# Pooling products split around the next score, and the pooling map multiplied into the output weights

**Trace summary.** How to read it: one execution, slowest core, us unless ns; L and a number is a source line. 1 busy time by engine, 2 the same in 40 slices (tenths; PEclk the granted TensorE clock), 3 DMA queues, 4 the chain that set the end, 5 groups by cost and what they waited for, 6 DMA issues and landing times.

```text
span 2176.6 us, 35163 instructions; the slowest of 8 cores (2167.7 to 2176.6 us)
## 1 busy us (share of the span) xinstructions
PE 2026.0 (93%) x12112; PEld 966.0 (44%) x12112; DVE 1416.7 (65%) x1723; ACT 1096.2 (50%) x1389; POOL 816.1 (37%) x741
## 2 busy tenths in 40 slices
PE   1889999999998999999999899999999899999997
PEld 0454444444444444444444444444444444444443
DVE  0475877247786787626777588743768758772677
ACT  1574744024578565304477675420447857540346
POOL 2132454114363355402454345520335435540233
PEclk9899999999999999999999999999999999999998
DMA  9891265636262045644614124464523412323303
GB/s 196 159 155 32 39 98 94 103 65 109 37 100 40 3 78 93 109 80 80 105 28 80 35 40 76 84 122 78 89 57 55 69 21 40 56 50 60 58 1 116
DMA packets 53180, 162.86 MB, mean 75 GB/s; under 512 B 25360, under 2 KB 30608, under 8 KB 38160
## 3 DMA queue, kind: packets, MB, share of 16 engines
q0 software_dynamic: 25040, 145.80, 39.1%
q1 hardware_dynamic: 27968, 14.82, 2.9%
HBM read 286.98 MB, written 8.39 MB: 136 GB/s over the span
## 4 chain that ended last, share of the span: by engine, by line
PE 72%; DVE 10%; issue 7%; ACT 6%; DMA 3%; POOL 2%; DVEq 0%; ACTq 0%; POOLq 0%
PE ps L499 41%; PE ps L689 11%; PE ps L670 10%; PE ps L563 2%; PE ps L611 2%; DMA ring<-w_q 2%; DVE xT L1087 2%; DVE U L1147 1%; ACT hT L868 1%; DVE xT L1105 1%; PE ps L582 1%; DMA ring<-w_dna 1%; DVE U L994 1%; PE ps L638 1%; PE ps L490 1%
## 5 line engine op out<-in xcount | busy, mean ns | idle before, releaser
L499 PE MATMUL ps<-hT,ring 128*128 128x512 bf16 x3168 | 700.7, 380 | 13.4 <-ACT hT L750 8.0
L904 ACT ACTIVATE U<-ps,vecs 128x1024 f32<-128x1024 f32 (+1 forms) x352 | 338.1, 988 | 713.7 <-PE ps L689 426.1
L384 POOL TENSOR_TENSOR U<-U 128x1024 bf16<-128x1024 f32 (+1 forms) x176 | 319.6, 1816 | 545.9 <-ACT U L909 545.3
L1147 DVE SCALAR_TENSOR_TENSOR U<-ps,vecs,U 128x1023 f32<-128x1023 f32 (+1 forms) x352 | 356.3, 1012 | 194.4 <-ACT U L904 194.3
L499 PEld LDWEIGHTS ps<-hT,ring 128*128 128x128 bf16 x3168 | 309.2, 98 | 389.4 <-issue 21.5
L1149 DVE SCALAR_TENSOR_TENSOR U<-ps,vecs,U 128x1023 f32<-128x1023 f32 (+1 forms) x352 | 357.5, 1016 | 37.4 <-DVE U L1147 0.9
L670 PE MATMUL ps<-U,ring 128*128 128x512 bf16 x1536 | 361.9, 380 | 1.3 <-issue 1.3
L689 PE MATMUL ps<-hT,ring 128*128 128x512 bf16 x1408 | 316.2, 379 | 6.2 <-DVE U L1149 3.5
L499 PE MATMUL ps<-U,ring 128*128 128x512 bf16 x1344 | 291.2, 379 | 1.8 <-DMA ring<-w_dna 1.8
L670 PEld LDWEIGHTS ps<-U,ring 128*128 128x128 bf16 x1536 | 150.3, 98 | 180.2 <-issue 4.1
L400 POOL TENSOR_TENSOR U<-xT 128x512 bf16<-128x512 f32 x96 | 122.1, 1273 | 255.2 <-DVE xT L1087 255.1
(11 more groups left out here) (92 smaller groups left out, 1584.1 us busy)
## 6 DMA issues: line engine op xcount, KB each, us to landing
ring<-w_mod POOLq DMA_DIRECT2D x48, 1024.0 KB, 10.4
ring<-w_up POOLq DMA_DIRECT2D x44, 1024.0 KB, 14.1
ring<-w_dna POOLq DMA_DIRECT2D x16, 896.0 KB, 9.9
ring<-w_out POOLq DMA_DIRECT2D x8, 1024.0 KB, 11.6
ring<-w_dnb POOLq DMA_DIRECT2D x8, 1024.0 KB, 10.2
y<-xT SPq DMA_DIRECT2D x24, 256.0 KB, 2.1
ring<-w_q POOLq DMA_DIRECT2D x4, 1024.0 KB, 11.0
xT<-x_in POOLq DMA_DIRECT2D x8, 512.0 KB, 36.6
```

Of the source, the lines that this page charges most:

```text
L384: e.tensor_tensor(out=mT[:, j % HALF, c0:c0 + n], in0=a_buf[:, 0:n], in1=g_buf[:, 0:n], op=ALU.mult).then_inc(S['gated'].sem, S['gated'].d ...
L499: ins = e.matmul(ps[:, 2 * s + h, :], lhs(k), rhs(k, c0 + h * 512, c0 + (h + 1) * 512), start=k == 0, stop=k == k_n - 1)
L904: e.activation(buf[:, 0:w], src, AF.Identity, bias=vecs[:, cbc + ch:cbc + ch + 1], scale=vecs[:, cwc + ch:cwc + ch + 1]).then_inc(S['ida'] ...
L1147: e.scalar_tensor_tensor(out=tv[:, :, 1:L], in0=sv[:, :, 0:L - 1], scalar=vecs[:, c_0:c_0 + 1], in1=tv[:, :, 1:L], op0=ALU.mult, op1=ALU.a ...
```

**Timings so far.**

| what | value |
|---|---|
| time, median of 3 runs | 2180.69 us (2176.21 to 2433.82) |
| time of the profiled execution | 2179.07 us |
| its span on the slowest core | 2176.6 us |
| PE (TensorE) busy | 2026.0 us, 93% |
| DVE (VectorE) busy | 1416.7 us, 65% |
| ACT (ScalarE) busy | 1096.2 us, 50% |
| POOL (GpSimd) busy | 816.1 us, 37% |
| matmuls of scores (L563) | 111.2 us, idle before them 17.5 us |
| matmuls of values (L582) | 75.1 us, idle before them 23.6 us |
| pooling products (L611) | 93.0 us, idle before them 0.9 us |
| pooling map (L623) | 17.0 us, idle before them 5.9 us |

**Task.**

```python
DEPTH = 4; POOL_WINDOWS = (2, 4, 8, 16)   # D_MODEL 1024, 8 query heads, 2 key heads, head_dim 64
def _pool_mixer(p, w_pool, pool_scale):
    ...
    mean = total / (end - start).astype(jnp.float32)[None, :, :, None]   # total: windowed sums of p
    d = (mean - pf).astype(p.dtype)
    y = jnp.einsum('btgc,gcd->btgd', d, w_pool).reshape(B, T, POOL_W)
    return y * pool_scale

def _trunk_layer(...):
    sh1, sc1, g1, sh2, sc2, g2 = mods
    h = x * (1.0 + sc1) + sh1
    q, k, v, p = _project(h, w_in)
    attn = attend(q, k, v)
    pool = _pool_mixer(p, w_pool, pool_scale)
    mix = jnp.concatenate([attn, pool], axis=-1) @ w_out
    x = _layer_norm(DEEPNORM_ALPHA * x + g1 * mix, ln1_g, ln1_b)
    h = x * (1.0 + sc2) + sh2
    ff = _conv_ffn(h, w_up, conv_w, conv_b, w_down)
    x = _layer_norm(DEEPNORM_ALPHA * x + g2 * ff, ln2_g, ln2_b)
    return x, k, v
```

**Patch.** Each pooling product is computed in two halves: its first four matmuls (k = 0 to 3) at the end of step n, behind the values of that step, and the other four in step n + 1 between the score and the values. The steps n are now 1, 4, 6, 8, 10, 12, 14, 19, 24, 29, 34, 39 and, from 4 on, all but 12 are steps in which the values of a query block end. The pooling map is no longer applied to the tokens. Instead GpSimd scales the transposed map by the channel scales at unit 30 (`wps`), TensorE multiplies it into the pooling half of the output weights at steps 41, 43, 45 and 47, two groups at a time, and ScalarE copies 128x1024 of the product back over that half of the ring's buffer. The output projection reads the centred means `dT` themselves and waits for the last fold. The host hands the map over with its two inner axes exchanged. The events `pmap` and `poolT` are replaced by `wps`, `fold` and `folded`.

```diff
--- before.py
+++ after.py
@@ -77,9 +77,10 @@
 STEPS = NU + LAG + 3
 
 
-PP_STEPS = (1, 4, 6, 8, 10, 12, 14, 17, 19, 22, 24, 29)
-PP_AT = {n: (i // 3, 'SSP'[i % 3], i % 3 % 2) for i, n in enumerate(PP_STEPS)}
-SUM_AT, PM_AT = {}, {}
+PP_STEPS = (1, 4, 6, 8, 10, 12, 14, 19, 24, 29, 34, 39)
+PP_UNITS = [(g, 'SSP'[i], i % 2) for g in range(4) for i in range(3)]
+PP_AT = {n + 1: PP_UNITS[i] for i, n in enumerate(PP_STEPS)}
+SUM_AT = {}
 t = 0
 for g in range(4):
     for sg in 'SP':
@@ -87,7 +88,7 @@
         for i in range(g + 2):
             SUM_AT[t] = (g, sg, i)
             t += 1
-        PM_AT[t + 2] = (g, sg)
+FOLD_AT = {41 + 2 * i: (i // 2, i % 2) for i in range(4)}
 MOD0_AT = {3 + 4 * i: 4 + i for i in range(8)}
 
 
@@ -185,9 +186,10 @@
         modsT = [sb("modsT%d" % i, [128, 2, 48], F32) for i in range(2)]
         coef = sb("coef", [128, 2, 8, 2, 8], F32)
         ring = [sb("ring%d" % i, [128, 4096], BF16) for i in range(NS)]
-        wpool = [sb("wpool%d" % i, [128, 4, 128], BF16) for i in range(2)]
+        wpool = sb("wpool", [128, 4, 128], F32)
+        wps = sb("wps", [128, 4, 128], BF16)
         kz = [sb("kz%d" % i, [128, 1792], BF16) for i in range(2)]
-        UW = 18220
+        UW = 17452
         U = sb("U", [128, UW], F32)
         ps = st.enter_context(nc.psum_tensor("ps", [128, 8, 512], F32))
         cur = [0]
@@ -204,11 +206,10 @@
             return v
 
         qT = carve(3072, BF16, (4, NTOK))
-        poolT = carve(3072, BF16, (4, NTOK))
+        dT = carve(3072, BF16, (4, NTOK))
         p32a = {'S': carve(1040, F32), 'P': carve(544, F32)}
         sA = carve(1040, F32)
         sB = carve(1040, F32)
-        dTt = {'P': carve(256, BF16), 'S': carve(512, BF16)}
         qs = [sA, carve(1040, F32)]
         t1 = sB
         p32 = [p32a, {'S': carve(1040, F32), 'P': carve(544, F32)}]
@@ -337,9 +338,9 @@
 
             def layer_loads(l):
 
-                if l > 1:
-                    e.wait_ge(S['pmap'].sem, S['pmap'].at((l - 2, 3, 'P')))
-                e.dma_start(out=wpool[l % 2][:].rearrange("p a b -> p (a b)"), in_=w_pool[l]).then_inc(S['wpld'].sem, S['wpld'].did(l, 16))
+                if l > 0:
+                    e.wait_ge(S['wps'].sem, S['wps'].at((l - 1, 3)))
+                e.dma_start(out=wpool[:].rearrange("p a b -> p (a b)"), in_=w_pool[l]).then_inc(S['wpld'].sem, S['wpld'].did(l, 16))
                 if l > 0:
                     e.wait_ge(S['pv'].sem, S['pv'].at((l - 1, NU - 1)))
                 else:
@@ -365,6 +366,13 @@
 
             def masks(l):
                 for n, (qb, kb, m, first, last) in enumerate(AUNITS):
+                    if n == 30:
+                        e.wait_ge(S['wpld'].sem, S['wpld'].at(l))
+                        if l > 0:
+                            e.wait_ge(S['fold'].sem, S['fold'].at((l - 1, 1, 1)))
+                        for g in range(4):
+                            col = V_PSC + l * 4 + g
+                            e.tensor_scalar(out=wps[:, g, :], in0=wpool[:, g, :], scalar1=vecs[:, col:col + 1], scalar2=None, op0=ALU.mult).then_inc(S['wps'].sem, S['wps'].did((l, g)))
                     if m is not None:
                         sign = 1 if m == 'lo' else -1
                         pt = PT[n % 4].rearrange("p (a b) -> p a b", a=8)
@@ -585,15 +593,29 @@
 
             def stage_b(l):
                 wp = v3(ring[rings.of(('p', l))[0]], 8)
-                spare = 0
+                busy = 7
+
+                def pooled(unit, ks):
+                    g, sg, h = unit
+                    c0 = SEG[sg][0] + 512 * h
+                    for k in ks:
+                        ins = e.matmul(ps[:, busy, :], wp[:, k, g * 128:(g + 1) * 128], hT[:, k, c0:c0 + 512], start=k == 0, stop=k == 7)
+                    return ins
+
                 for n in range(STEPS if l == 0 else NU + LAG):
                     if n < NU:
                         score(l, n)
+                    if n in PP_AT:
+                        g, sg, h = PP_AT[n]
+                        pooled(PP_AT[n], range(4, 8)).then_inc(S['pp'].sem, S['pp'].did((l, g, sg, h)))
+                        if n == max(PP_AT):
+                            rings.ended(('p', l), ('pp', (l, g, sg, h)))
+                            passed[('p', l)] = (l, 0, n)
                     if 0 <= n - LAG < NU:
                         values(l, n - LAG)
                     if l == 0 and n in TURN_AT:
                         qb = TURN_AT[n]
-                        bk, spare = 6 + spare, 1 - spare
+                        bk = 13 - busy
                         claim(('turn', l, qb), [bk])
                         e.wait_ge(S['normd'].sem, S['normd'].at((l, qb)))
                         if n == min(TURN_AT) and l == 0:
@@ -601,29 +623,21 @@
                         for c in range(4):
                             ins = e.matmul(ps[:, bk, c * 128:(c + 1) * 128], o_tok[qb % 4][:, c * 128:(c + 1) * 128], identb[:], start=c == 0, stop=c == 3, skip_group_check=True)
                         ins.then_inc(S['turn'].sem, S['turn'].did((l, qb)))
-                    if n in PP_AT:
-                        g, sg, h = PP_AT[n]
-                        bk, spare = 6 + spare, 1 - spare
+                    if n + 1 in PP_AT:
                         weights(('p', l))
-                        claim(('pp', l, g, sg, h), [bk])
-                        c0 = SEG[sg][0] + 512 * h
-                        for k in range(8):
-                            ins = e.matmul(ps[:, bk, :], wp[:, k, g * 128:(g + 1) * 128], hT[:, k, c0:c0 + 512], start=k == 0, stop=k == 7)
-                        ins.then_inc(S['pp'].sem, S['pp'].did((l, g, sg, h)))
-                        if n == max(PP_AT):
-                            rings.ended(('p', l), ('pp', (l, g, sg, h)))
-                            passed[('p', l)] = (l, 0, n)
-                    if n in PM_AT:
-                        g, sg = PM_AT[n]
-                        e.wait_ge(S['wpld'].sem, S['wpld'].at(l))
-                        for h in range(SEG[sg][1] // 512):
-                            bk, spare = 6 + spare, 1 - spare
-                            claim(('pm', l, g, sg, h), [bk])
-                            e.wait_ge(S['dT'].sem, S['dT'].at((l, g, sg)))
-                            e.matmul(ps[:, bk, :], wpool[l % 2][:, g, :], dTt[sg][:, h * 512:(h + 1) * 512], start=True, stop=True).then_inc(S['pmap'].sem, S['pmap'].did((l, g, sg, h)))
-                        S['pmap'].table[(l, g, sg)] = S['pmap'].n
+                        busy = 13 - busy
+                        claim(('pp', l) + PP_AT[n + 1], [busy])
+                        pooled(PP_AT[n + 1], range(4))
+                    if n in FOLD_AT:
+                        i, pair = FOLD_AT[n]
+                        wo = v3(weights(('out', l, i)), 8)
+                        claim(('fold', l, i, pair), [6, 7])
+                        for g in (2 * pair, 2 * pair + 1):
+                            e.wait_ge(S['wps'].sem, S['wps'].at((l, g)))
+                            ins = e.matmul(ps[:, 6 + g % 2, :], wps[:, g, :], wo[:, 4 + g, :], start=True, stop=True)
+                        ins.then_inc(S['fold'].sem, S['fold'].did((l, i, pair)))
                     if l == 0 and n in MOD0_AT:
-                        bk, spare = 6 + spare, 1 - spare
+                        bk = 13 - busy
                         mod_piece(0, MOD0_AT[n], (0, 0, n), bk)
 
             def sums(l, which, p):
@@ -657,14 +671,15 @@
                         else:
                             for i in range(4):
                                 e.wait_ge(S['landed%d' % i].sem, S['landed%d' % i].at((l, 4 * tb + i)))
-                        e.wait_ge(S['poolT'].sem, S['poolT'].at((l, 3, 'P' if tb == 0 else 'S')))
+                        e.wait_ge(S['dT'].sem, S['dT'].at((l, 3, 'P' if tb == 0 else 'S')))
+                        e.wait_ge(S['folded'].sem, S['folded'].at((l, 1, 1)))
                     elif dc == 0:
                         e.wait_ge(S['gated'].sem, S['gated'].at((l, 21, 'P' if tb == 0 else 'S')))
                     claim(('prod', l, which, tb, dc), [bk])
                     w = ws[dc // 4]
                     for k in range(8):
                         if which == 1:
-                            rhs = qT[:, k, c0:c0 + 512] if k < 4 else poolT[:, k - 4, c0:c0 + 512]
+                            rhs = qT[:, k, c0:c0 + 512] if k < 4 else dT[:, k - 4, c0:c0 + 512]
                         else:
                             rhs = mT[:, k, c0:c0 + 512]
                         ins = e.matmul(ps[:, bk, :], w[:, k, (dc % 4) * 128:(dc % 4 + 1) * 128], rhs, start=k == 0, stop=k == 7)
@@ -819,14 +834,12 @@
                         e.wait_ge(S['pp'].sem, S['pp'].at((l, g, sg, h)))
                         e.copy(dst, ps[:, bk, :].rearrange("p (a b) -> p a b", a=nseq)).then_inc(S['p32'].sem, S['p32'].did((l, g, sg, h)))
                         banks.ended(('pp', l, g, sg, h), ('p32', (l, g, sg, h)))
```

(22 more changed lines are left out.)

**Predicted.** TensorE was taken to bound steps with a product, ScalarE those without, with waits for VectorE at block ends; per layer 7 + 3 - 1, less 1 for overlap, is 8 us, four layers 32, 2181 - 32 = 2149; predicted 2150 us, range 2136 to 2166.

**After the run.** Change in run time: +0.57%.

| | before | after |
|---|---|---|
| time, median | 2177.35 us (5 runs) | 2189.35 us (5 runs, 2188.96 to 2189.47) |
| ratio after to before, 95% interval | | 1.0057 (1.0046 to 1.0068) |
| span of the profiled execution | 2176.6 us | 2187.6 us |
| ScalarE busy | 1096.2 us | 1084.1 us |

The changed kernel is slower, by 0.57% or about 12 us, where 32 us of gain were forecast. A few executions of several kernels took from 30 to over 300 us longer, with the cores of a die at a lower clock; they are in no ratio, and they move no median that is given here by more than 1 us, save the 2180.69 us of three runs.

What follows compares the result with a forecast made beforehand.

Steps and rivals of the forecast that it cites:

- Four equal layers: Attention stage of all four layers: each was taken to gain the same 8 us, 32 us in all.
- the 8 us of one layer: Attention stage, per layer: 7 us of waits plus 3 of ScalarE, less 1 for the last fold and 1 for overlap.
- The strongest counter-case: Layer 0 weight loads run late and each last fold stalls the projection by several us: gain eaten, about 2190 us.
- The waits for the normalisation vanish, 7 us a layer: Query block ends: half products cover TensorE's waits for VectorE; about six of 1.0 to 1.4 us a layer vanish.
- ScalarE nets 3 us a layer: Attention stage: map evictions of 7 us a layer go, four fold copies of about 1 us each come, netting 3 us.
- The last fold costs 1 us: Just before the output projection: the last fold and its copy cost 1 us a layer.
- Folding the map is cheaper than applying it: Attention stage: four fold copies, about 1 us each, replace twelve mapping matmuls and evictions, 7 us of ScalarE a layer.
- the 9 us that the sum had for them: Attention steps, per layer: 7 us of vanished waits and 3 us of ScalarE, less 1 us for overlap.
- a balance of TensorE and ScalarE from spreading the products: Steps 19 to 40 of the attention stage: spreading five products there balances the two engines; no separate size given.

**Why the prediction was wrong.**

The main cause of the slower time is the choice of PSUM banks in layer 0. Transposed attention outputs and modulation products were given the very bank that the next pooling product takes, so TensorE waited 1.2 to 2.3 us behind each of four transpositions for VectorE's copy, and 2.5 us more before modulation products. With nothing changed but banks taken strictly in turn, the kernel took 2179.53 us in place of 2189.35, ratio to before 1.0003 in place of 1.0057, and layer 0's attention stage 81.6 us in place of 91.8. The rest is why the forecast gain of 32 us was not there to be lost.

- **Four equal layers.** The sum took the 8 us of one layer four times, from the diff's pooling lines and the rows of layer 1. Layer 0 has other users of banks 6 and 7, and the line of the diff that picks their bank was not read. This step failed: its attention stage went from 83.6 to 91.8 us, and to 81.6 with the banks in turn. The strongest counter-case named late weight loads, and its 2190 us came close to the 2189.35 measured, but by another mechanism: no wait of the folds for a weight load stands in the trace.
- **The waits for the normalisation vanish, 7 us a layer.** The forecast counted about six waits of 1.0 to 1.4 us; the kernel before has five in layer 1, 5.05 us in all, and 18.8 us in its four layers, so 7 us a layer was more than there was to gain. And they did not vanish. Half a product does stand on each side of the score, but the sum took the moment of normalisation as fixed. Over the kernel the values waited 18.4 us for it after the change. The windowed sums had moved up to ten steps later, and VectorE, in program order, ran them ahead of two normalisations: the waits of 0.9 to 1.4 us became fewer and two of 2.0 and 2.6 us came. With whole products in the new places and banks in turn, the sums one step earlier, such waits were 10.5 us and the kernel took 2175.24 us, 0.19% under before: the cover is worth something there, 8 us of waits in all.
- **ScalarE nets 3 us a layer.** The size was right: busy time in layer 1's stage fell from 59.6 to 56.8 us. As a saving in time it did not show: ScalarE's idle time before its exps, copies and map evictions grew from 54.4 to 76.6 us over the kernel. Where ScalarE had been the limit, in the steps without a product, no run tells what its shorter work gave.
- **The last fold costs 1 us.** The term was mis-sized, and the late sums had no term at all. The end of the stage, from last score to projection, grew from 3.1 to 8.2 us in layer 1. With the folds left out altogether it was still 7.9, held by VectorE's late sums; with the folds but the products and sums in their old places it was 6.3, held by the fold's copy. So the fold alone costs 3 us there, and the late sums alone 4.7. The waits of 2.60, 0.87 and 1.29 us just before the output projection also left its first 5 us at a granted clock of 0.64, 15 matmuls in place of 24: about 2 us in each of layers 1 to 3 that no term had.
- **Folding the map is cheaper than applying it.** This stood behind the ScalarE term, and in the old places it is not so. With folding alone, the products whole and where they had been, the kernel took 2198.39 us, 0.92% over before. Most of that was the end of the stage, 12.5 us longer over the four layers; and GpSimd's scaling of the map ran beside VectorE's sums and took 5.5 us, ahead of the masks, for which TensorE waited 2.75 us in layer 1. In the new places, with banks in turn, leaving all folding out saved 7 us (2172.65 us), so it costs that much there. What the map would cost in those places was not run.

What was right: the steps from unit 16 to 45 did get faster, 41.8 to 38.8 us in layer 1, and the first sixteen by 1.3. That is half of the 9 us that the sum had for them. The forecast put part of it down to a balance of TensorE and ScalarE from spreading the products; that the places matter is shown, for with the fold and whole products these steps took 45.4 us in the old places and 37.2 in the new, but by which engine is open.

The Trainium skill's page "TensorE: Matmul & The Clock Gate" ("Back-to-back issue gap") gives a formula for the isolated gap from start to start at the full clock, from which an estimate for 512 columns is 215.8 ns; the trace of the kernel before agrees, with 1.73 us for eight matmuls of a pooling product. For a stream of such matmuls the same section has about 131 ns; here the measured 216 ns decide. The section "HAM oscillation" of that page of the Trainium skill describes a kernel whose waits for DMA between bursts of matmuls bring the clock back to half. Here the waits before the projection are for VectorE and ScalarE and each is shorter than those, and the clock fell as well, to the 0.64 above.

**What to carry to other kernels.**

When a product is spread over steps, follow every other user of its buffers, in the layers that differ too: "the other bank than the open one" is not "the bank freed longest ago". When work on one engine is moved to cover a wait, ask what its consumers do: moving the products later moved VectorE's sums into the end of the stage, and the cover was paid back there. An engine's saved busy time counts only where that engine ends the waits, and work taken off the busy path still has a place on some queue (here a scaling ahead of GpSimd's masks).

**What the runs showed of the hardware.**

VectorE and GpSimd slow each other. A VectorE addition of 538 columns of 32-bit floats took 0.72 us with GpSimd idle and 3.03 us while GpSimd masked two tiles; four GpSimd scalings of 128x128 took 3.06 us in the kernel after the change, beside 1.4 us of VectorE work, and 5.53 with folding alone in the old places, where VectorE worked beside them nearly throughout. The Trainium skill's page "GPSIMD Engine Reference" ("Key points") says that the two share their SBUF interfaces, with contention when VectorE reads two SBUF inputs; these additions read two, and the trace agrees, with the numbers above.

TensorE's clock fell to its lower level (1.2 GHz) around single waits of 2.0 to 2.6 us. After a wait of 2.27 us a pair of score matmuls took 1.06 us, against 0.59 at the full clock. After a wait of 2.02 us in the middle of layer 1's stage the granted clock was 0.50 from 677 to 680 us, though TensorE was busy again. At the end of that stage, with waits of 2.60, 0.87 and 1.29 us, it was still 1.00 up to 710 us, behind the first of them, and 0.50 from 711 to 717, so the projection began slow. A wait of 1.89 us in layer 0 was followed by no fall (1.00 from 105 to 113 us). Such stretches stand twice in the attention stage of each of layers 1 to 3 of the changed kernel; the kernel before has two in these three stages together, both in layer 2.
